# Expert layer: the next rows turned among the gate tiles, their low parts later, eight ring slots

## The edit

Three edits. The ring has eight slots instead of six, so that load q waits for PE to begin load q - 7. PE turns the next item's rows behind gate tile 8 (`M_TURN` = 11 - 3) instead of behind load 12. DVE takes the low part of the last hidden tile (p = 11) after the low part of a load instead of before it, and the low part of the next rows at p = 13, after the low part of a load, instead of at p = 12 before one. ACT's order is as it was.

```diff
-M_SLOTS, M_HI = 6, 4
+M_SLOTS, M_HI = 8, 4
 M_AHEAD = M_HI - 1
+M_TURN = UF - 3
@@ PE, for each gate tile f
                     if f:
                         turn_hidden(i, f - 1)
+                    if f == M_TURN and i + 1 < ITEMS:
+                        turn_rows(i + 1)
@@ PE, for each down load c
                     if c == 0:
                         turn_hidden(i, UF - 1)
-                    if c == 1 and i + 1 < ITEMS:
-                        turn_rows(i + 1)
@@ DVE, moe_items, for each load p
-                        if 1 <= p <= UF:
+                        if 1 <= p < UF:
                             h = UF * i + p - 1
                             v.wait_ge(a_mhh, h + 1)
                             v.tensor_tensor(r32(GT_LO[:, h % UF, :]), bank(2 + h % 2, 0, P), high(GT_HI[:, h % UF, :]),
                                             ALU.subtract).then_inc(v_mhl, 1)
-                        if p == UF + 1 and i + 1 < ITEMS:
-                            rows_low(i + 1)
                         n = q + 2
                         if n < ALL_M:
                             moe_low(n)
+                        if p == UF:
+                            h = UF * i + p - 1
+                            v.wait_ge(a_mhh, h + 1)
+                            v.tensor_tensor(r32(GT_LO[:, h % UF, :]), bank(2 + h % 2, 0, P), high(GT_HI[:, h % UF, :]),
+                                            ALU.subtract).then_inc(v_mhl, 1)
+                        if p == UF + 2 and i + 1 < ITEMS:
+                            rows_low(i + 1)
```

## What the kernel has to compute

```python
logits = t @ router_w + router_b              # t: 640 tokens x 1024
top_v, top_i = top_k(logits, 2)
w = softmax(top_v)
gates = sum(one_hot(top_i, 8) * w[..., None])
for e in range(8):
    y += gates[:, e:e+1] * ((silu(t @ wg[e]) * (t @ wu[e])) @ wd[e])
```

## Baseline

| | us |
|---|---|
| median of three runs | 3464.98 |
| the profiled execution | 3466.47 |
| its span | 3464.8 |
| PE busy | 2955.9 (85%) |
| DVE busy | 1785.1 (52%) |
| ACT busy | 1284.8 (37%) |
| mean granted clock of PE | 0.902 |

### One profiled run, no edit

The page is one execution under the profiler, slowest core; times in us unless marked ns, Lnnn a source line. Parts: engine busy times, 40 slices in busy tenths (PEclk is TensorE's granted clock), DMA queues, the critical chain, the costliest instruction groups (busy, mean ns, idle before and its releaser), DMA issues.

```text
span 3464.8 us, 48262 instructions
## 1 busy us (share of the span) xinstructions
PE 2955.9 (85%) x19932; PEld 2639.4 (76%) x19932; DVE 1785.1 (52%) x2666; ACT 1284.8 (37%) x1886; POOL 337.2 (10%) x335
## 2 busy tenths in 40 slices
PE   6995888896899999799768889965999889898992
PEld 5993788675799899599657867764888788887882
DVE  2214344567622222432424446674777777777776
ACT  2114121344222121121141224422666666666662
POOL 0000221100200000100012220021000000000002
PEclk8995898798999999799669969987999999999996
DMA  5243110100121222412311010003888888988893
GB/s 197 82 164 112 50 43 9 54 1 1 50 73 64 89 73 67 157 63 74 116 45 50 27 54 1 1 13 153 311 310 330 293 334 305 329 309 321 314 328 140
DMA packets 76504, 477.22 MB, mean 138 GB/s; under 512 B 10224, under 2 KB 13808, under 8 KB 26864
## 3 DMA queue, kind: packets, MB, share of 16 engines
q1 hardware_dynamic: 52672, 316.84, 25.1%
q0 software_dynamic: 23616, 157.30, 12.5%
HBM read 455.49 MB, written 27.53 MB: 139 GB/s over the span
## 4 chain that ended last, share of the span: by engine, by line
PE 68%; DVE 15%; DMA 5%; issue 4%; ACT 4%; POOL 3%; SPq 0%; DVEq 0%; ACTq 0%; POOLq 0%
PE psum L1245 11%; PE psum L1144 9%; PE psum L812 7%; PE psum L1265 5%; PE psum L835 5%; PE psum L1174 4%; PE psum L927 3%; PE psum L944 3%; PE psum L1105 3%; DVE ring_rounded L1612 3%; PE psum L1052 2%; PE psum L1010 2%; PE psum L1017 2%; DVE stage_rounded L1612 2%; PE psum L1037 2%
## 5 line engine op out<-in xcount | busy, mean ns | idle before, releaser
L1245 PE MATMUL psum<-stage_rounded 128*128 128x256 f32 x3488 | 588.7, 292 | 58.6 <-DVE ring_rounded L1612 37.5
L1245 PEld LDWEIGHTS psum<-stage_rounded 128*128 128x128 f32 x3488 | 515.2, 196 | 81.0 <-DVE ring_rounded L1612 51.6
L1612 DVE TENSOR_TENSOR ring_rounded<-ring,stage_rounded 128x2048 fp32r<-128x2048 f32 (+1 forms) x193 | 425.2, 2216 | 7.8 <-ACT stage_rounded L1543 7.8
L1543 ACT CAST stage_rounded<-ring 128x2048 fp32r<-128x2048 f32 (+1 forms) x193 | 358.3, 1858 | 171.0 <-DMA ring<-in_moe_gu 85.2
L1265 PE MATMUL psum<-stage_rounded 128*128 128x512 f32 x874 | 264.2, 408 | 32.8 <-DVE ring_rounded L1612 21.6
L1245 PE MATMUL psum<-ring_rounded,stage_rounded 128*128 128x256 f32 x1000 | 288.5, 288 | 0.0
L1265 PEld LDWEIGHTS psum<-stage_rounded 128*128 128x128 f32 x874 | 166.9, 193 | 80.9 <-DVE ring_rounded L1612 30.7
L1612 DVE TENSOR_TENSOR stage_rounded<-stage,stage_rounded 128x2048 fp32r<-128x2048 f32 (+1 forms) x96 | 212.9, 2227 | 1.3 <-ACT stage_rounded L1543 1.3
L1445 ACT ACTIVATE stage<-psum,arena 128x640 f32<-128x640 f32 (+1 forms) x180 | 126.5, 706 | 229.3 <-DVE arena L1928 229.3
L1543 ACT CAST stage_rounded<-stage 128x2048 fp32r<-128x2048 f32 (+1 forms) x96 | 179.4, 1869 | 74.4 <-PE psum L1265 29.3
L1245 PEld LDWEIGHTS psum<-ring_rounded,stage_rounded 128*128 128x128 f32 x1000 | 197.5, 197 | 0.4
(11 more groups left out here) (297 smaller groups left out, 6114.2 us busy)
## 6 DMA issues: line engine op xcount, KB each, us to landing
ring<-in_moe_gu SPq DMA_DIRECT2D x63, 1024.0 KB, 6.6
ring<-in_moe_gu POOLq DMA_DIRECT2D x62, 1024.0 KB, 7.0
ring<-in_ada SPq DMA_DIRECT2D x48, 1024.0 KB, 4.8
stage<-in_moe_gu SPq DMA_DIRECT2D x31, 1024.0 KB, 6.3
stage<-in_moe_gu POOLq DMA_DIRECT2D x31, 1024.0 KB, 5.5
ring<-in_moe_down SPq DMA_DIRECT2D x28, 1024.0 KB, 6.7
ring<-in_moe_down POOLq DMA_DIRECT2D x28, 1024.0 KB, 5.9
ring<-in_unit SPq DMA_DIRECT2D x22, 1024.0 KB, 4.8
```

Of the source, the lines that this page charges most:

```text
L1245: mm = pe.matmul(bank(h % 2, 0, 2 * P), r32(x[:, cols]), w[:, k, :], start=(k == 0 and m == 0), stop=(k == KD - 1 and m == 2))
L1543: act.copy(r32(M_HIGH[q % M_HI][:, 0:n]), M_SLOT[q % M_SLOTS][:, 0:n]).then_inc(a_mhi, 1)
L1612: v.tensor_tensor(r32(w), w, high(M_HIGH[q % M_HI][:, 0:n]), ALU.subtract).then_inc(v_mlo, 1)
```

## Expected

PE was taken as the bound, 85% busy, waiting 87.6 us for VectorE's low parts of weights, with a falling clock second. Gains 35 + 14 + 29 + 15 = 93 us from 3466.5 gave 3374, range 3346 to 3418.

## Measured

New time over old: 0.9684, so faster.

The changed kernel takes 3352.78 us (median; 3350.56 to 3354.70), the kernel before 3462.65 us beside it: a ratio of 0.9684, 95% interval 0.9667 to 0.9701. That is 110 us faster; 93 were forecast (3374, range 3346 to 3418). The two profiled spans are 3464.8 and 3350.9 us, 113.9 apart, and the first gate tiles of the second and of the last item stand 760.6 us apart (2476.6 to 3237.2) instead of 870.9. So an item takes 50.7 us instead of 58.1, and that is 110.3 us of the difference; the work ahead of and behind these items gives the rest.

The account below looks back on a forecast made before the run.

Parts of the forecast that it names:

- The row turn: Turning rows behind tile 8 removes PE's load 14 wait: 2.2 us per item, 35 us in all, bounds 28 and 40.
- My own working of VectorE's queue: VectorE's steps followed from the start of tile 10: nothing late, smallest margin 0.7 us, both VectorE edits cost nothing.
- Load 2: PE's wait there, 23.6 us in total, falls to 0.60 us an item with eight slots: gain 14, bounds 4 and 18.
- Waits at loads 3 to 12: Scattered PE waits, 36 us, of which eight slots could remove 33; 29 taken, bounds 10 and 33.
- The reserve that I kept for the transfer rate: At loads 3 to 12, 29 us taken instead of 33, since items of 52.3 us need 351 GB/s.
- The clock: 15 stretches at 1.2 GHz cost PE 23 us; two thirds of long waits go: gain 15, bounds 0 and 23.
- The mechanism of the late loads: At loads 3 to 12 ScalarE's cast waits for a load still on its way: 85.2 us of its idleness.
- SyncE's queue: Last item's store waits until about tile 1; a load behind it starts some 2 us late, with 12.4 available: nothing.
- A: Rival, chance 0.17: the DMA rate becomes the bound and loads again come late; gain 64, 3402 us.
- B: Rival, chance 0.10: waits go but as many half-speed clock stretches stay; gain 78, 3389 us.
- C: Rival, chance 0.08: slots bring next to nothing as delivery is slow; row turn alone gains, 35 + 5, 3427 us.
- D: Rival, chance 0.04: the rows' own transfer comes late, needed some 23 us after permission; at 32 us, 3518 us.

Follow-up runs that it names:

- e6: Changed kernel with PE's turn of the rows put back behind load 12, VectorE's new order and eight slots kept: 3356.6 us, ratio 0.9701.
- e4: Changed kernel with VectorE's low part of load q + 2 in front of the product of tile p instead of behind it: 3319.4 us, ratio 0.9581.
- e1: Changed kernel with six slots instead of eight, the row turn and both VectorE edits kept: 3441.7 us, ratio 0.9926.
- e2: Kernel before with eight slots and nothing else changed: 3409.5 us, ratio 0.9847.
- e8: Kernel before, six slots, with only VectorE's low part of load q + 2 put first in every step: 3369.9 us, ratio 0.9734.
- e9: Kernel before with only ScalarE's cast of load q + 3 put behind the moves, Silu and hidden high part: 3404.5 us, ratio 0.9842.
- e11: Kernel before, six slots, with the order edits of e8 and e9 together: 3350.5 us, ratio 0.9684.
- e5: Changed kernel with both VectorE edits undone, early row turn and eight slots kept: 3375.7 us, ratio 0.9753.

## Review

### Why the prediction was right

*The row turn* (forecast 35 us, of which 28 the wait): right in size. The wait at load 14, 28.0 us over the stage, is gone, and loads 13 to 15 take 2.72 us each as worked out. The transposes cost 0.85 us net behind tile 8 (an item's gate tiles take 35.31 us in the median, 34.46 in e6), so the 0.2 us of cover that I gave them isn't there. What was wrong is which edit does it: I gave the whole gain to the turn's place and costed the two edits of VectorE at nothing. By the four kernels with eight slots either does much of it alone, VectorE's order more (51 us of 56, the turn 33, falls of the clock included), and with the turn moved the edits of VectorE still bring 23. The size came out because the change has all edits in it; for the turn alone it would have been too high, and in so far it was luck. My own working of VectorE's queue held this: with the low part of load 14 ready at 11.0 and needed at 11.8 there was no room for 1.2 us of rows ahead of it.

*Load 2* (14 us): 23.6 - 8.8 = 14.8. The 0.6 us that I said would stay is 0.53.

*Waits at loads 3 to 12* (29 us): 37, all but 0.2 of it. The reserve that I kept for the transfer rate was the mis-sized part. The changed kernel moves 357 to 363 GB/s and e4 375 to 389 in windows without a wait of PE. The estimate from the Trainium skill's share (HBM Reference, Specifications (TRN2), 358 GB/s, 51.3 us an item) is undercut by e4's 48.8 us; the trace agrees with the same section where it says that a core streaming alone goes above its share.

*The clock* (15 us): all 14 stretches went, some 24 us at 1.7 each by the earlier trace rows. The upper bound (23) was right and the value taken was not: I assumed that a third of the long waits would stay, and none over 0.8 us did. I also let this gain follow each wait in proportion; alone, the parts brought next to none of it (e1, e2).

*Sum:* 80 us of waits (89.0 to 8.9), 24 of the clock and 6 of faster down loads less the turn's new cost make the 110. The two terms taken too small, by 8 and 9 us, account for the forecast's shortfall of 17. Of the signs named, the items came out just faster (50.7 us, not 51 to 53). One working was off without touching the sum: the 87.6 us of waits stand over 16 items' time, so they are 5.5 us an item and not 5.2.

*The mechanism of the late loads* was half told. "ScalarE's cast waits for a load still on its way" was right, and eight slots cure it; but e8 and e9 show that PE suffered mostly through the order of ScalarE's and VectorE's steps, not for want of the load.

*SyncE's queue:* the store of the last item now holds SyncE for up to 4.7 us, 16 times, 59.7 in all, as the queue's waits in the kernel after say below (it was 9.9 us in total, 8 times), and the fetch of the rows takes 11.0 us to land instead of 8.0. Neither reaches PE, as costed.

```profile
SPq L712 <- ACT stage L1559: 59.7, 16, 4.7
```

*The rivals.* A (rate) is excluded by the profile after (DMA share 0.94, casts wait 2.5 us); e4 has both of A's signs (0.96 to 0.98, 28.2 us) and is faster all the same. B (clock) is excluded by the profile after, C (slots bring next to nothing) by e2, D (rows late) by 11.0 us against 23. That the terms would not add up was in none of them: e1 and e2 give 78 us where both together give 110.

### What to carry to other kernels

In an engine's hand-written order, put first what another engine needs soonest and what is ready longest; a step that may wait for a DMA belongs behind those that others wait for. One such edit (e8) gave 90 of the 110 us that three edits and 16 KB more per partition gave, and with the slots it gave 142. When a wait is charged to an engine, follow its queue back to the instruction that stood idle in front of it, and ask whether the awaited one depended on it at all. Mending one queue can also make another step late, as in e11. And gains needn't add up: here the waits nearly did (27 and 51 us alone, 80 together), the time at 1.2 GHz did not, and two edits that cure one wait gave 33 and 51 us alone and 56 together. Time each edit alone and beside the others before dividing the gain.

### What was unexpected of the hardware

The same wait doesn't always cost the clock. In e2 PE waits 1.83 us at load 14 in item after item. One such wait in the timeline of e2, and the windows around it (columns as in the earlier trace rows, granted clock third from the end):

```profile
2849.86 8.69 PE L1265 MATMUL psum<-stage_rounded 128*128 128x512 f32 x30 [1.83 <-DVE stage_rounded L1612]
```

```profile
2846.00:2850.00 4.00, 2.17 (x10) 1.48 (x10) 3.62 (x3) 1.29 (x2) 0.53 (x1) 1.00 0.64 225
2850.60:2853.80 3.20, 3.20 (x9) 2.43 (x9) 3.20 (x3) 1.75 (x1) 0.00 (x0) 0.50 0.68 253
2854.00:2858.00 4.00, 4.00 (x19) 3.29 (x19) 2.61 (x2) 2.41 (x2) 0.53 (x1) 1.00 0.39 115
```

The clock falls to 1.2 GHz 0.6 us behind this wait's end and stays there for 3.4 us. In 12 items in a row it fell so, 1.2 us behind the wait's end in the first of them and then about 0.1 us earlier in each, down to 0.1 us; in the two items before these and the two behind them the same 1.83 us left it at 2.4 GHz (items of 54.7 us with a fall, of 53.1 without). In the kernel before 5 of the 16 waits at load 14 were followed by a fall. Waits of 0.5 us (after) and 0.9 us (e5) were followed by none in 16 items each. So in these runs what a wait costs hangs on its length and, at the same length, on where it falls in time; items of even length can meet the bad place again and again. Why just these items were met, the runs don't settle.
